# Decoder trunk on one core: a third quad projected on unscaled x in the setup, and the first head's gate steps one quad later

**Trace summary.** How to read it: one execution, slowest core, us unless ns; L and a number is a source line. 1 busy time by engine, 2 the same in 40 slices (tenths; PEclk the granted TensorE clock), 3 DMA queues, 4 the chain that set the end, 5 groups by cost and what they waited for, 6 DMA issues and landing times. The chain is left out here.

```text
span 2127.2 us, 41400 instructions
## 1 busy us (share of the span) xinstructions
PE 2027.7 (95%) x15182; PEld 1908.3 (90%) x15182; DVE 1422.3 (67%) x2644; ACT 1015.4 (48%) x1554; POOL 328.4 (15%) x570
## 2 busy tenths in 40 slices
PE   8899999999999999989999799999999999989997
PEld 7898889898999899988999799898888988989997
DVE  5674665648557484766655567878888888885543
ACT  5544443444433344443333336557466574564444
POOL 2010212212103021030100021131211312201000
PEclk9999999999999999999999899999999999999998
DMA  7484858676749476585974466676666766766852
GB/s 216 103 267 138 306 164 279 194 252 211 238 131 317 127 241 219 165 312 177 330 228 161 124 197 183 185 206 183 211 198 177 215 189 204 213 211 207 277 184 85
DMA packets 339301, 437.41 MB, mean 206 GB/s; under 512 B 19592, under 2 KB 298936, under 8 KB 337692
## 3 DMA queue, kind: packets, MB, share of 16 engines
q1 hardware_dynamic: 298700, 297.85, 46.2%
q0 software_dynamic: 40224, 137.30, 18.9%
q10 hardware_dynamic: 224, 0.05, 0.0%
HBM read 355.05 MB, written 80.06 MB: 205 GB/s over the span
## 5 line engine op out<-in xcount | busy, mean ns | idle before, releaser
L147 PE MATMUL bank<-xn_hi,w_hi 128*128 128x288 f32 x3584 | 1089.3, 304 | 21.7 <-ACTq L1218 5.8
L148 PE MATMUL bank<-xn_lo,w_hi 128*128 128x288 f32 x3584 | 1064.8, 297 | 0.0
L149 PE MATMUL bank<-xn_hi,w_lo 128*128 128x288 f32 x3584 | 1061.7, 296 | 0.0
L134 DVE TENSOR_TENSOR w_lo<-w_raw,w_hi 128x1024 fp32r<-128x1024 f32 x512 | 622.5, 1224 | 560.0 <-ACT w_hi L128 550.1
L128 ACT ACTIVATE w_hi<-w_raw 128x1024 fp32r<-128x1024 f32 x512 | 540.0, 1059 | 856.5 <-PE bank L149 721.5
L147 PEld LDWEIGHTS bank<-xn_hi,w_hi 128*128 128x128 f32 x3584 | 679.5, 190 | 57.4 <-issue 30.4
L148 PEld LDWEIGHTS bank<-xn_lo,w_hi 128*128 128x128 f32 x3584 | 680.8, 190 | 1.6
L149 PEld LDWEIGHTS bank<-xn_hi,w_lo 128*128 128x128 f32 x3584 | 681.8, 190 | 0.0
L2124 POOL DMA_DIRECT2D out_ssm_s<-ssd_state x64 | 48.1, 758 | 301.5 <-DVE ssd_state L2563 238.5
L1452 DVE SCALAR_TENSOR_TENSOR state<-state,decay,bank 128x512 f32<-128x512 f32 x128 | 86.9, 741 | 0.0
L2397 ACT ACTIVATE ssd_state<-ssd_state,ssd_we 128x128 f32<-128x128 f32 x256 | 82.5, 415 | 0.0
(11 more groups left out here) (490 smaller groups left out, 2283.4 us busy)
## 6 DMA issues: line engine op xcount, KB each, us to landing
w_raw<-in_w_in_ab SPq DMA_DIRECT2D x224, 512.0 KB, 4.3
w_raw<-in_w_in_c SPq DMA_DIRECT2D x128, 512.0 KB, 4.2
w_raw<-in_w_out_ab SPq DMA_DIRECT2D x64, 512.0 KB, 4.2
w_raw<-in_w_out_c SPq DMA_DIRECT2D x64, 512.0 KB, 4.2
state<-in_state_gla POOLq DMA_DIRECT2D x64, 256.0 KB, 7.3
out_gla_s<-state POOLq DMA_DIRECT2D x64, 256.0 KB, 5.5
state<-in_state_mlstm_c POOLq DMA_DIRECT2D x64, 256.0 KB, 6.7
out_mc_s<-state POOLq DMA_DIRECT2D x64, 256.0 KB, 4.8
```

Source lines behind the costliest of these rows:

```text
L134: dve.tensor_tensor(core.w_lo[:, j], core.w_raw[:, j % RAW], core.w_hi[:, j].bitcast(F32), ALU.subtract).then_inc(ws["split"], 1)
L147: pe.matmul(banks[m][:, 0:T], core.w_hi[:, j, kk, col], hi[:, k], start=f, stop=False)
L148: pe.matmul(banks[m][:, 0:T], core.w_hi[:, j, kk, col], lo[:, k], start=False, stop=False)
L149: ins = pe.matmul(banks[m][:, 0:T], core.w_lo[:, j, kk, col], hi[:, k], start=False, stop=e)
```

**Timings so far.**

- three runs: 2120.73, 2123.7, 2127.72 us; median 2123.7
- the profiled execution: 2128.71 us, its span 2127.2 us
- busy, share of the span: PE 95%, PE's weight load 90%, DVE 67%, ACT 48%, POOL 15%
- mean granted TensorE clock: 0.984 of full speed
- the setup block, by PE's work: from 5.2 us to 62.8 us of the span
- the first turn's four quads: from 68.6 us to 129.2 us

**Reference program.**

```python
def _rms(x):
    return x * lax.rsqrt(jnp.mean(jnp.square(x), axis=-1, keepdims=True) + EPS)
...
    proj = h @ w_in                       # h = rmsnorm(x, norm_ab)
    qg, kg, vg, zg, ag, qm, km, vm, om, zm, im, fm = _split(proj, AB_SPLITS)
    gate = jax.nn.log_sigmoid((ag @ gla_w_a2 + gla_b_a).astype(F32)) / GLA_GATE_TEMP
```

**Modification.**

- **Order of x on PE:** the third chunk is turned before the first unit, the fourth between units (0, 0) and (0, 1). The second chunk goes through banks 0 to 3 (`tile_bank`), so it doesn't wait for the first chunk's copies. SP stores a chunk of x as soon as it is turned.
- **Sums of squares:** ACT squares a chunk one step later; DVE adds two chunks' squares (`half_sum`, twice), and PE sums 2 times 4 tiles where it summed 16.
- **Third quad:** quad 2 (the first half of v) is projected in the setup on unscaled x, after quad 1. The swap to scaled x waits for quad 2's units. ACT copies the result out at the start of the mixers, DVE multiplies it by the factor at (3, 1).
- **DVE's order in the setup** around the factor is another (first excerpt below).
- **First turn:** it has quads 3 to 5. All steps of `Gates0` stand one quad later, and the exponentials, the differences and the factors stand at (5, 3), with the stacks.

```diff
--- before.py
+++ after.py
@@ setup: TensorE's banks, the DMA queue @@
+RAWQ = 3
...
+        def tile_bank(k):
+
+            return B[k % 4] if k // 4 == 1 else B[4 + k % 4]
...
             for j in range(UNITS):
+                wait_turned(sp, j)
+                sp.dma_start(scr["x0T"][:, chunk(j)], xT[:, chunk(j)]).then_inc(stored[j], 16)
                 load_unit(sp, core, ws, 1, j, wq[:, UK * j:UK * j + UK, 1024:1024 + GW])
             for src, slot, row in plan[5:]:
                 sp.dma_start(par[row:row + src.shape[0], slot], src).then_inc(e["par_in_late"], 16)
-            for j in range(UNITS):
-                wait_turned(sp, j)
-                sp.dma_start(scr["x0T"][:, chunk(j)], xT[:, chunk(j)]).then_inc(stored[j], 16)
-            for quad in (2, 3):
+            for quad in range(2, RAWQ + 2):
                 for j in range(UNITS):
-                    c0 = 2048 + (quad - 2) * GW
+                    c0 = 2048 + (quad - 2) * GW if quad < 4 else 4096
                     load_unit(sp, core, ws, quad, j, wq[:, UK * j:UK * j + UK, c0:c0 + GW])
@@ setup: VectorE @@
-                split_lo_unit(dve, core, ws, 2, c)
+                split_lo_unit(dve, core, ws, RAWQ, c)
...
+            def half_sum(half):
+                dve.wait_ge(e["sq_scalar"], 2 * half + 2)
+                dve.tensor_tensor(sq[:, chunk(2 * half)], sq[:, chunk(2 * half)], sq[:, chunk(2 * half + 1)], ALU.add).then_inc(e["summed"], 1)
...
                 split_lo_unit(dve, core, ws, 0, c)
+                if c == 2:
+                    half_sum(0)
+            half_sum(1)
             dve.wait_ge(e["gate_w_hi"], 1)
             dve.tensor_tensor(gw[2][:], gw[0][:], gw[1][:].bitcast(F32), ALU.subtract).then_inc(e["gate_w_lo"], 1)
-            split_lo_unit(dve, core, ws, 1, 0)
             dve.wait_ge(e["total"], 1)
             dve.tensor_scalar(var[:], B[4][:, 0:T], 1.0 / D, EPS, ALU.mult, ALU.add).then_inc(e["variance"], 1)
-            for j in range(1, UNITS):
-                split_lo_unit(dve, core, ws, 1, j)
+            split_lo_unit(dve, core, ws, 1, 0)
+            split_lo_unit(dve, core, ws, 1, 1)
             dve.wait_ge(e["r_first"], 1)
             rsqrt_newton(dve, r[:], var[:], t1[:], st).then_inc(e["root"], 1)
+            split_lo_unit(dve, core, ws, 1, 2)
+            split_lo_unit(dve, core, ws, 1, 3)
...
                 ins.then_inc(e["scaled"], 1)
-                if c:
-                    swap_low(c - 1)
-            swap_low(UNITS - 1)
+            for j in range(UNITS):
+                split_lo_unit(dve, core, ws, 2, j)
+            for c in range(UNITS):
+                swap_low(c)
@@ setup: ScalarE @@
-                if c in range(UNITS):
-                    act.activation(sq[:, chunk(c)], xT[:, chunk(c)], ACT.Square).then_inc(e["sq_scalar"], 1)
+                if c:
+                    act.activation(sq[:, chunk(c - 1)], xT[:, chunk(c - 1)], ACT.Square).then_inc(e["sq_scalar"], 1)
+            act.activation(sq[:, chunk(3)], xT[:, chunk(3)], ACT.Square).then_inc(e["sq_scalar"], 1)
...
+            for j in range(UNITS):
+                split_hi_unit(act, core, ws, 2, j)
+            act.wait_ge(ws["used"], 3 * UNITS)
+            for m in range(2):
+                ins = act.activation(first[:, 2 + m], pairs[1][m][:, 0:T], ACT.Copy)
+            ins.then_inc(e["first_out"], 1)
             for c in range(UNITS):
                 act.wait_ge(e["scaled"], c + 1)
-                act.wait_ge(ws["used"], 2 * UNITS + c + 1)
+                act.wait_ge(ws["used"], RAWQ * UNITS + c + 1)
                 act.activation(core.xn_hi[:, chunk(c)], xT[:, chunk(c)], ACT.Copy).then_inc(e["high"], 1)
-                split_hi_unit(act, core, ws, 2, c)
+                split_hi_unit(act, core, ws, RAWQ, c)
@@ setup: TensorE @@
-                if c:
-                    wait_turned(pe, c - 1)
+                if c == 1:
+                    pe.wait_ge(e["norm_w"], 1)
+                if c >= 2:
+                    wait_turned(pe, 2 * c - 4)
...
-            def total(c):
-                pe.wait_ge(e["sq_scalar"], c + 1)
-                for k in range(4 * c, 4 * c + 4):
-                    ins = pe.matmul(B[4][:, 0:T], core.ones[:], sq[:, k], start=k == 0, stop=k == KT - 1)
+            def total(half):
+                pe.wait_ge(e["summed"], half + 1)
+                for k in range(4):
+                    ins = pe.matmul(B[4][:, 0:T], core.ones[:], sq[:, 8 * half + k], start=half == 0 and k == 0, stop=half == 1 and k == 3)
...
             turn(1)
+            turn(2)
+            wait_turned(pe, 1)
             unit(0, 0)
-            turn(2)
+            turn(3)
             unit(0, 1)
-            turn(3)
             unit(0, 2)
             wait_turned(pe, 3)
             total(0)
+            unit(0, 3)
             total(1)
-            unit(0, 3)
-            total(2)
-            total(3)
...
             unit(1, 3)
-
+            pe.wait_ge(e["first_out"], 1)
+            for j in range(UNITS):
+                unit(2, j)
@@ Gates0: scalar, tensor and vector; each at == (i, j) becomes (i + 1, j) @@
-U_STEPS = {(2, 0): (0, 1), (2, 1): (2, 3), (2, 2): (4, 5), (2, 3): (6, 7)}
+U_STEPS = {(3, 0): (0, 1), (3, 1): (2, 3), (3, 2): (4, 5), (3, 3): (6, 7)}
...
-        if at == (2, 1):
-            dve.tensor_tensor(g["front"][:], g["front"][:], g["root"][:].unsqueeze(1).broadcast_to([P, 4, T]), ALU.mult)
-        if at == (2, 3):
+        if at == (3, 1):
+            dve.wait_ge(third[0], 5)
+            for x, n in ((g["front"][:], 4), (third[1], 2)):
+                dve.tensor_tensor(x, x, g["root"][:].unsqueeze(1).broadcast_to([P, n, T]), ALU.mult)
+        if at == (3, 3):
@@ ab_mixers @@
-            load_head(sp, 0, 0, 0, first=4)
+            load_head(sp, 0, 0, 0, first=5)
...
-                for i in range(2 if sml is None else 0, slots):
+                for i in range(RAWQ if sml is None else 0, slots):
...
+                if sml is None:
+                    a_evac(act, 0, 0, 0, 2)
...
-                        if ml == 0 and (i, j) == ((5, 0) if sml is None else (4, 3)):
+                        if ml == 0 and (i, j) == ((5, 3) if sml is None else (4, 3)):
                             a_e0(act, "gla", h, st)
...
-                        if ml == 0 and (i, j) == ((4, 3) if sml is None else (4, 1)):
+                        if ml == 0 and (i, j) == ((5, 3) if sml is None else (4, 1)):
                             v_gla_differences(dve, h)
-                        if ml == 0 and (i, j) == ((5, 2) if sml is None else (5, 1)):
+                        if ml == 0 and (i, j) == ((5, 3) if sml is None else (5, 1)):
                             v_gla_factors(dve, h, st)
```

More of the change, by code:

```diff
@@ L326, in setup @@
         names = ("norm_in par_in par_in_late ident made pool dve act x_turned turned_scalar turned_vector norm_turned norm_w raw_high raw_done "
-                 "sq_scalar total variance r_first root scaled high normed first_out d_wide par_turned "
+                 "sq_scalar summed total variance r_first root scaled high normed first_out d_wide par_turned "
                  "gate_w_in gate_w_hi gate_w_lo product").split()
@@ L474, in _ @@
                     act.wait_ge(e["x_turned"], k + 1)
-                    act.activation(xT[:, k], B[4 + k % 4][:, 0:T], ACT.Copy).then_inc(e["turned_scalar"], 1)
+                    act.activation(xT[:, k], tile_bank(k)[:, 0:T], ACT.Copy).then_inc(e["turned_scalar"], 1)
                 if c == 0:
@@ L481, in _ @@
                 split_hi_unit(act, core, ws, 0, c)
-                if c in range(UNITS):
-                    act.activation(sq[:, chunk(c)], xT[:, chunk(c)], ACT.Square).then_inc(e["sq_scalar"], 1)
+                if c:
+                    act.activation(sq[:, chunk(c - 1)], xT[:, chunk(c - 1)], ACT.Square).then_inc(e["sq_scalar"], 1)
+            act.activation(sq[:, chunk(3)], xT[:, chunk(3)], ACT.Square).then_inc(e["sq_scalar"], 1)
             act.wait_ge(e["gate_w_in"], 48)
             act.activation(gw[1][:], gw[0][:], ACT.Copy).then_inc(e["gate_w_hi"], 1)
-            for j in range(UNITS):
-                split_hi_unit(act, core, ws, 1, j)
+            split_hi_unit(act, core, ws, 1, 0)
+            split_hi_unit(act, core, ws, 1, 1)
             act.wait_ge(e["variance"], 1)
             rsqrt_act(act, r[:], var[:], st).then_inc(e["r_first"], 1)
+            split_hi_unit(act, core, ws, 1, 2)
+            split_hi_unit(act, core, ws, 1, 3)
             act.wait_ge(ws["used"], 2 * UNITS)
@@ L502, in _ @@
                         act.activation(core.parT[:, s * P + c0:s * P + n], B[5 + s % 2][:, (s // 2) * P + c0:(s // 2) * P + n], ACT.Copy)
-            act.wait_ge(ws["used"], 3 * UNITS)
-            for m in range(2):
-                ins = act.activation(first[:, 2 + m], pairs[1][m][:, 0:T], ACT.Copy)
-            ins.then_inc(e["first_out"], 1)
         @block.tensor
@@ L522, in unit @@
                 pe.wait_ge(e["raw_done"], j + 1)
```

(22 more changed lines are left out.)

22 lines of the change are left out of this document (11 added, 11 removed).

**Estimate beforehand.** PE, busy for 95% of the span, was taken to bound the kernel. Terms of -3.9 (through quad 5), +4.7 (new wait) and +1.5 (clock) made +2.3 us, from 2123.7 to 2126.0 us median; range 2119 to 2131 us.

**After the run.** Run time stayed within half a per cent, up by 0.23%.

Timed beside each other on one chip, 14 runs each, the changed kernel took a median of **2129.22 us** (2125.06 to 2131.76) and the kernel before 2123.3 (2120.27 to 2128.01): ratio 1.0023, 95% interval 1.0014 to 1.0032. By the 0.3% bound that is no change; inside the interval it is a loss of 3.0 to 6.8 us. The ratio is not the quotient of the two medians: by the ratio the loss is 4.9 us, by the medians 5.9. The forecast was 2126.0, +2.3.

The account below looks back on a forecast made before the run.

Parts of the forecast that it names:

- Sums of squares: Setup: eight of the 16 matmuls against ones leave PE, -3.7 us; DVE's two additions cost nothing.
- Order of x: Start of setup: third-chunk transposes fill a 0.65 us hold-up, but the dense unit starts later; 0, 0.6 either way.
- two cases for the full pace: Setup: full pace comes at the same moment, winning 0.65 us, or after as much dense work, costing about as much.
- The border: Between setup and mixers: DVE comes free earlier, so PE's wait falls from 5.8 to 5.5 us, -0.3 us.
- feeding: Quad 2 in the setup: its first low part is ready with 5 us to spare, so no wait; 0.
- Up to the end of quad 5: From the start through quad 5: sums, border and moved quad together make -3.9 us.
- The end of the first turn: At `t_att`: its input comes 17.5 us after the gates' quad, PE's cover is 12.8; new wait of +4.7 us.
- the gates' chain is not late: Rival, end of first turn: wait only 1.4 us, too short for the clock; -2.5, 2121.2 us; chance 0.15.
- The clock: Behind the new wait at `t_att`: 14 matmuls run at slow pace, +1.5 us, ends 0 and 1.8.
- The clock holds: Rival, at `t_att`: the wait comes but no slow pace follows; +0.8, 2124.5 us; chance 0.1.
- The states arrive late: Rival, after `t_att`: states or quad 2's weights land late, PE waits again; +8.8, 2132.5 us; chance 0.08.
- the gain doesn't come: Rival, setup: third chunk or DVE late, PE waits; 1 to 4 us on top of +2.3, 2127 to 2130; chance 0.07.

Follow-up runs that it names:

- e6: The kernel before with only the new order of x, its banks and its stores; 2125.28 us, ratio 1.0005.
- e2: The kernel before with the new order of x and the half sums, still two quads in the setup, gates' steps unmoved; 2117.79 us, ratio 0.9982.
- second pair of profiles: Both kernels profiled again, unchanged: the changed kernel 2125.33 us, ratio 1.0010; the kernel before 2126.48 us in one run.
- e1: The changed kernel with the first turn's gate steps from (3, 3) on and the differences one unit earlier; 2116.88 us, ratio 0.9976.
- e3: The changed kernel with ten unused f32 products on PE ahead of the first head's wait at `t_att`; 2122.92 us, ratio 1.0003.
- e5: e1 with eight unused f32 products on PE behind the setup's third quad, before the mixers; 2117.22 us, ratio 0.9966.
- e9: e5 once more, timed beside a repeat of e1 on one chip; 2117.84 us, ratio 0.9972.
- e7: e2 with eight unused f32 products on PE behind the setup's second quad; 2118.01 us, ratio 0.9971.
- e8: e1 once more, on another chip; 2120.85 us, ratio 0.9983.

**Why the prediction was right, and where it was not.**

- **Sums of squares, -3.7.** Confirmed: two groups of 2.10 us where two of 4.04 stood is 3.88 us, and e6 against e2 gives 3.8 with the scatter of two profiles.
- **Order of x, 0 with 0.6 either way.** e6's time agrees, but it can't tell 0 from 0.6. Two waits go, the 0.65 us that the prediction counted and one of 0.64 at 10.74 that it did not, and the first dense unit starts later (17.23 in the changed kernel, 14.88 before). Which of the prediction's two cases for the full pace holds isn't shown: it comes at about 21 (the last slow matmul starts at 20.53) and 18.6 us in the two profiles of the kernel before, at 21.0 in the first of the changed one, and between 19.2 and 22.4 in the others with that setup. What the first trace didn't show is that this moment varies by itself.
- **The border, -0.3, the moved quad +0.1, SP's queue and feeding 0.** 5.52 by 5.81 us, in both profiles of each kernel; PE waits for no split in quad 2.
- **Up to the end of quad 5, -3.9.** PE reaches `t_att` 4.0 us earlier (138.04 by 142.02), and 4.5 earlier in the second pair of profiles (137.34 by 141.85). That the first comes so near is in part luck. The mixers start at 76.24 where 77.8 was forecast, in the main because the gates' product starts at 37.66 and not at 38.8. Their three quads then take 1.3 us longer than forecast, 1.0 of it in the first unit behind the border (6.03 by 5.02). So the end of quad 5 comes at 125.1 where 125.3 was forecast.
- **The end of the first turn, +4.7.** 4.8 in both profiles. The chain is late as the prediction counted it, quad end against quad end, so "the gates' chain is not late" is out. e1 shows the same from the other side.
- **The clock, +1.5: the term that failed in size.** It measured 3.0 us in `t_att` and 0.4 behind it, 3.4 in all, outside the ends of 0 and 1.8. I took the price from the 14 slow matmuls behind a stop of 3.54 us, as if every stop were followed by the same number of slow steps. Behind this stop, 7.8 us of work went at half speed (142.87 to about 150.7). "The clock holds" is out too: e3 gave the term back.
- **The states arrive late; the gain doesn't come.** No wait of PE for states or weights stands in the second head's first quads, and none in the setup behind its first transposes.

That the median of 2129.22 us lies inside the range is luck in part. The forecast's own span was 2124 to 2127; the room above it, to 2131, was kept for PE waiting in the setup. That did not happen; the clock term's excess of 1.9 us lies there instead.

With the measured clock the sum is -4.0 + 4.8 + 3.4 = +4.2 us, or -4.5 + 4.8 + 3.4 = +3.7 by the second pair. The second head's value products (transposes of `v_stack`) come 4.35 and 3.75 us late, so the terms add up. The first pair, the kernel before and then the changed one:

```profile
243.46 0.60 PE L977 MATMUL bank<-ident,v_stack 128*128 128x128 f32 x4
...
247.81 0.60 PE L1002 MATMUL bank<-ident,v_stack 128*128 128x128 f32 x4
```

The second pair has 243.29 and 247.04. Counted from PE's first instruction, which starts at 5.22 and 5.59 in the first pair and at 5.21 and 4.85 in the second, both pairs give the same: 4.0 and 4.1 us.

By the ratios the loss was 4.9 and 2.1 us, on either side of these sums; by the medians 5.9 and 3.4. Both intervals (3.0 to 6.8, and 0.4 less to 4.7 more) hold both sums. Behind 560 us, where nothing differs between the programs, single profiles scatter by up to 2 us: from the fifth head's value products to the sixth's it is 126.4 and 127.4 us in the two profiles of the kernel before, 125.4 and 127.4 in those of the changed one. Whether the rest is this scatter is open.

By the Trainium skill (TensorE: Matmul & The Clock Gate, "Why this matters for your kernels") idle gaps between bursts are to be avoided. The trace agrees: here the gap's second price was 3.4 us, beside its first of 4.8.

**What to carry to other kernels.**

Work that leaves the busy engine is a gain only if the slowest chain behind it moves too: the change took 4 us from PE and moved a 14.5 us chain on DVE and ACT nearer to its reader by a quad, and e1 had both the gain and the quad by starting that chain one unit earlier. Price a new stop of PE by the half-speed work behind it as well as by its length, and don't take one stop's price for another's: it was 1.5 us behind 3.54, some 1.2 to 2.7 behind the border (first units of 4.8 to 6.0 us by 3.35 to 3.55), and 3.4 here. Where a stop can't be avoided, plain products into an unread bank through it gave the second price back, in e3 and, in e5 and e9, at a border that both kernels had always paid for. In e7, where 1.94 us of the stop were left, it did not.

**What I had not expected of the hardware.**

- **The same stop has no fixed price.** Behind the border's 5.5 to 5.8 us the mixers' first unit took 5.02 and 5.96 us (kernel before), 6.03 and 6.03 (changed), 5.25 (e6), 5.89 (e2, e3), 4.79 and 4.82 (e1, e8), 3.35 and 3.55 with the stop filled. What varies is when the clock falls: in e8 2.0 us after PE's last matmul, in the changed kernel 4.9 us (70.72 to about 75.6). The Trainium skill (TensorE: Matmul & The Clock Gate, "What's actually happening") says that the number of slow matmuls at a start differs between runs of one kernel; the two profiles of the kernel before agree, with 24 and 15 in the setup's first unit. Behind the border they have 15 and 24 in the first unit.
- **A short stop can cost as well.** 1.94 us in e7 was followed by half speed, 1.66 and 1.63 us in e5 and e9 were not, nor was 1.47 us. These are single profiles.
- **The clock stayed low through seven busy microseconds.** At `t_att` it was 0.50 from about 140.5 to 150.7, at the border for about 6.8 us. Ahead of its rise at the border PE ran 288-column matmuls; at `t_att` it ran products of 32 to 128 columns until 149.71. No run here changes the one and not the other.
